# Two fused blocks in fp32: the second block's first products on unscaled x, with the tokens' factors applied to the results

### What is the reference?

```python
def rmsnorm_2(x, g):
    xf = x.astype(jnp.float32)
    y = xf * lax.rsqrt(jnp.mean(xf * xf, axis=-1, keepdims=True) + EPS)
    return (y * g.astype(jnp.float32)).astype(x.dtype)
...
    # end of the first block
    y = (jax.nn.gelu(gate, approximate=True) * val) @ w_down[l]
    x = x + rmsnorm(y, post_ffn_g[l])
...
    # start of the second block
    h = rmsnorm_2(x, norm_mix[l])
    (sb_q, sb_k, sb_v, sb_g,
     gla_q, gla_k, gla_v, gla_r, gla_g,
     sgu_u, sgu_v, sgu_g) = jnp.split(h @ w_in[l], IN_OFFSETS, axis=-1)
```

### What was edited?

The additions of y to x run over the first 1024 columns of both token blocks first. The first eight chunks of x, not multiplied by the tokens' factors, are then transposed and made into high and low parts. The other eight are transposed by TensorE between the first products of gla_qk. The first product waits for two low parts. The squares of x, the root and the reciprocal are spread among the pieces of gla_qk. For results of the kind T the factors are laid along the free axis by two matmuls (x_row), and VectorE multiplies by them when it evacuates, now both banks; for the kind tok the factor is a scale of one value per partition in the evacuation. y_tok and the gain are placed so that the parts of chunks 0 to 7 do not overwrite what is still read. One weight split of VectorE moves behind the additions. mix2 is not written for this norm any more. The waits of later phases are renumbered.

```diff
+        x_row = keep("x_row", [P, S])
         keep("spacer", [P, 16])
         hT_hi, hT_lo = region([("hT_hi", [P, KC, S], F32R), ("hT_lo", [P, KC, S], F32R)])
-        y_tok, ffn_gain = region([("y_tok", [P, NB, D], F32), ("ffn_gain", [P, D], F32)])
+        (y_all,) = region([("y_all", [P, 4, D], F32)])
+        ffn_gain, y_tok = y_all[:, 0, :], (y_all[:, 3, :], y_all[:, 1, :])
...
+        def x_bank(c):
+            pair = 2 - 2 * (GROUP["gla_qk"][0] % 2)
+            return bank[(4, 5, 6, 7, pair, pair + 1, 4, 5)[c // 2]][:, c % 2 * S:(c % 2 + 1) * S]
...
             root(5, 4, mean_ready, root_ready)
-            x_squares(5, 5)
-            root(6, 5, mean_ready, root_ready)
-            scale_part(mix2, x_tok, 6, lambda b, c: st(5)[:, b:b + 1])
-            act.wait_ge(fr_loaded, 32)
-            act.wait_ge(fr_done, 1)
-            act.activation(fr_hi[:, :, :], fr_raw[:, :, :], ACT.Copy).then_inc(fr_split_hi, 1)
-            phase(3)
-            g = GROUP["gla_qk"][0]
+            def x_chunks(chunks):
+                at = GAIN_AT["norm_mix_2"]
+                for c in chunks:
+                    if c % 2 == 0:
+                        act.wait_ge(tr_done, (3 * KC + c) // 2 + 1)
+                    ins = act.activation(hT_hi[:, c, :], x_bank(c), ACT.Copy, scale=gains[:, at + c:at + c + 1])
+                    if c % 2:
+                        ins.then_inc(hiT_done, 1)
+            def x_squares_of(c):
+                for b in range(NB):
+                    act.wait_ge(x_added, 5 + 2 * c + b)
+                    square(x_tok[:, b, c * D // 2:(c + 1) * D // 2], part_sq[:, b, c:c + 1], squares, junk2[:, 0:D // 2])
+            def x_side(j):
+                if j in (0, 1):
+                    x_chunks(range(8 + 4 * j, 12 + 4 * j))
+                if j == 2:
+                    x_squares_of(1)
+                if j == 3:
+                    root(6, 5, mean_ready, root_ready)
+                    act.wait_ge(fr_loaded, 32)
+                    act.wait_ge(fr_done, 1)
+                    act.activation(fr_hi[:, :, :], fr_raw[:, :, :], ACT.Copy).then_inc(fr_split_hi, 1)
+            x_chunks(range(8))
+            x_squares_of(0)
+            group(GROUP["gla_qk"][0], side=x_side)
+            g = GROUP["gla_v"][0]
+            act.wait_ge(rstd_ready, 6)
             group(g)
-            act.activation(gqk[:, 0, :, :].rearrange("p a b -> p (a b)"), out_of(g, 0), ACT.Copy, scale=HD ** -0.5).then_inc(banks_free, 1)
-            g = GROUP["gla_v"][0]
-            act.wait_ge(fr_done, 2)
-            act.wait_ge(r_one, 1)
-            act.activation(rT[0:16, :], bank[4][0:16, 0:S], ACT.Copy).then_inc(r_copied, 1)
-            group(g)
-            copy_out(gvv[:, 0, :], g)
+            copy_out(gvv[:, 0, :], g, scale=st(5)[:, 0:1])
...
-            dsts = [(sbq, 0), (sbq, 4), (sbk, 0), (sbk, 4)]
             for n in range(6):
                 g = GROUP["sb_q"][0] + n
                 group(g, side=lambda j, n=n: gla_side(4 * n + j // 2) if j % 4 == 0 else None)
-                if n < 4:
-                    copy_out(dsts[n][0][:, dsts[n][1]:dsts[n][1] + 2, :].rearrange("p a b -> p (a b)"), g)
-                else:
-                    copy_out(sbv[:, 0, W * (n - 4):W * (n - 3)], g)
+                if n >= 4:
+                    copy_out(sbv[:, 0, W * (n - 4):W * (n - 3)], g, scale=st(5)[:, 0:1])
...
             def both(dst, g, func):
                 for b in range(NB):
-                    copy_out(dst[b], g, b, func)
+                    copy_out(dst[b], g, b, func, st(5)[:, b:b + 1])
...
+            def token_out(dst, g):
+                dve.tensor_scalar(dst, out_of(g, 1), st(5)[:, 1:2], None, ALU.mult).then_inc(banks_free, 1)
...
                 for e in range(2):
                     g = GROUP["w_down"][e]
                     group(g, i, 48, side=last_glu if i + e == 0 else None,
-                          take=lambda g=g, e=e, i=i: gained_out(y_tok, ffn_gain, g, i, 4 + e, e))
-            residual(5, 4, y_tok, evacuated(GROUP["w_down"][3]), 18)
-            rstd(6, 5, 18, D)
-            scale_rows(mix2, x_tok, lambda b, c: st(5)[:, b:b + 1])
-            dve.wait_ge(fr_split_hi, 2)
-            dve.tensor_tensor(fr_lo[:, :, :], fr_raw[:, :, :], fr_hi[:, :, :].bitcast(F32), ALU.subtract).then_inc(fr_split_lo, 1)
-            phase(3)
+                          take=lambda g=g, e=e, i=i: gained_out(y_tok, ffn_gain, g, i, 4 + e, e),
+                          ahead=PLAN[g][1] - 1 if i + e == 2 else None)
+            dve.wait_ge(banks_free, evacuated(GROUP["w_down"][3]))
+            total_squares(4)
+            rstd(5, 4, 0, D)
+            def onto_rows(c, blocks):
+                cols = slice(c * D // 2, (c + 1) * D // 2)
+                for b in blocks:
+                    dve.scalar_tensor_tensor(out=x_tok[:, b, cols], in0=y_tok[b][:, cols], scalar=st(4)[:, b:b + 1],
+                                             in1=x_tok[:, b, cols], op0=ALU.mult, op1=ALU.add).then_inc(x_added, 1)
+            def x_chunks(chunks):
+                at = GAIN_AT["norm_mix_2"]
+                for c in chunks:
+                    if c % 2 == 0:
+                        dve.wait_ge(hiT_done, (3 * KC + c) // 2 + 1)
+                    dve.scalar_tensor_tensor(out=hT_lo[:, c, :], in0=x_bank(c), scalar=gains[:, at + c:at + c + 1],
+                                             in1=hT_hi[:, c, :].bitcast(F32), op0=ALU.mult, op1=ALU.subtract).then_inc(loT_done, 1)
+            def x_side(j):
+                if j in (0, 1):
+                    x_chunks(range(8 + 4 * j, 12 + 4 * j))
+                if j == 2:
+                    dve.wait_ge(squares, 18)
+                    total_squares(5, 2)
+                    dve.tensor_scalar(st(5), st(5), 1.0 / D, EPS, ALU.mult, ALU.add).then_inc(mean_ready, 1)
+                if j == 3:
+                    dve.wait_ge(root_ready, 6)
+                    dve.reciprocal(st(5), st(5)).then_inc(rstd_ready, 1)
+                    dve.wait_ge(fr_split_hi, 2)
+                    dve.tensor_tensor(fr_lo[:, :, :], fr_raw[:, :, :], fr_hi[:, :, :].bitcast(F32), ALU.subtract).then_inc(fr_split_lo, 1)
+                if j == 5:
+                    dve.wait_ge(row_spread, 1)
+                    dve.tensor_copy(x_row[:, :], bank[7][:, 0:S]).then_inc(row_ready, 1)
+                if j == 6:
+                    level_masks()
+            def rows_out(dst, g, b):
+                dve.tensor_tensor(dst, out_of(g, b).rearrange("p (a n) -> p a n", n=S),
+                                  x_row[:, :].unsqueeze(1).broadcast_to([P, 2, S]), ALU.mult).then_inc(banks_free, 1)
+            onto_rows(0, (0, 1))
+            x_chunks(range(2))
+            onto_rows(1, (0,))
+            x_chunks(range(2, 4))
+            onto_rows(1, (1,))
+            split(FIRST_PIECE[GROUP["gla_qk"][0]] + SLOTS - 2)
+            x_chunks(range(4, 8))
             def level_masks():
                 dve.wait_ge(second_dve, 19)
             g = GROUP["gla_qk"][0]
-            group(g, side=lambda j: level_masks() if j == 2 else None)
-            copy_out(gqk[:, 1, :, :].rearrange("p a b -> p (a b)"), g)
+            group(g, side=x_side)
+            dve.wait_ge(row_ready, 1)
+            dve.scalar_tensor_tensor(out=gqk[:, 0, :, :], in0=out_of(g, 0).rearrange("p (a n) -> p a n", n=S), scalar=HD ** -0.5,
+                                     in1=x_row[:, :].unsqueeze(1).broadcast_to([P, 2, S]), op0=ALU.mult, op1=ALU.mult
+                                     ).then_inc(banks_free, 1)
+            rows_out(gqk[:, 1, :, :], g, 1)
             g = GROUP["gla_v"][0]
+            dve.wait_ge(fr_done, 2)
+            dve.wait_ge(r_one, 1)
+            dve.tensor_tensor(rT[0:16, :], bank[4][0:16, 0:S], x_row[0:16, :], ALU.mult).then_inc(r_copied, 1)
+            dve.wait_ge(rstd_ready, 6)
             group(g)
-            copy_out(gvv[:, 1, :], g)
+            token_out(gvv[:, 1, :], g)
...
                 group(g, side=lambda j, n=n: gla_side(4 * n + j // 2) if j % 4 == 0 else None)
                 if n < 4:
-                    copy_out(dsts[n][0][:, dsts[n][1] + 2:dsts[n][1] + 4, :].rearrange("p a b -> p (a b)"), g)
+                    for b in range(NB):
+                        rows_out(dsts[n][0][:, dsts[n][1] + 2 * b:dsts[n][1] + 2 * b + 2, :], g, b)
                 else:
-                    copy_out(sbv[:, 1, W * (n - 4):W * (n - 3)], g)
+                    token_out(sbv[:, 1, W * (n - 4):W * (n - 3)], g)
...
-                            pe.wait_ge(loT_done, first * KC + max(k + 1, 4))
+                            pe.wait_ge(loT_done, first * KC + max(k + 1, ahead))
...
-            for n in (5, 6, 7, 8):
+            def x_chunks(chunks):
+                for c in chunks:
+                    for b in range(NB):
+                        ins = pe.transpose(x_bank(c)[:, b * P:(b + 1) * P], x_tok[:, b, c * P:(c + 1) * P], ident[:, :])
+                    if c % 2:
```

(44 more changed lines are left out.)

### What did one profiled run look like?

The page is one execution under the profiler, slowest core; times in us unless marked ns, Lnnn a source line. Parts: engine busy times, 40 slices in busy tenths (PEclk is TensorE's granted clock), DMA queues, the critical chain, the costliest instruction groups (busy, mean ns, idle before and its releaser), DMA issues.

```text
span 1680.9 us, 28894 instructions
## 1 busy us (share of the span) xinstructions
PE 1644.2 (98%) x11198; PEld 1501.7 (89%) x11198; DVE 1007.8 (60%) x1437; ACT 877.3 (52%) x1264; POOL 21.8 (1%) x46
## 2 busy tenths in 40 slices
PE   8999999999999999999999999989999999999996
PEld 8989998879999999999998888878998888898885
DVE  5566667556666666666664444473666455776565
ACT  6355557446555554554453444354434695655455
POOL 3000000000000000000000000010000000000000
PEclk9999999999999999999999999999999999999999
DMA  7654541554666666666665665556566547655641
GB/s 232 203 157 140 162 139 45 193 163 153 192 189 188 187 193 200 200 199 190 197 213 177 200 205 189 175 149 169 166 180 176 162 147 245 185 176 176 195 155 64
DMA packets 154574, 295.09 MB, mean 176 GB/s; under 512 B 13428, under 2 KB 15624, under 8 KB 153592
## 3 DMA queue, kind: packets, MB, share of 16 engines
q1 hardware_dynamic: 153512, 289.76, 55.7%
q0 software_dynamic: 944, 4.14, 0.7%
q10 hardware_dynamic: 32, 0.01, 0.0%
HBM read 291.51 MB, written 2.10 MB: 175 GB/s over the span
## 4 chain that ended last, share of the span: by engine, by line
PE 95%; DVE 2%; ACT 1%; issue 0%; DMA 0%; ACTq 0%; SPq 0%; DVEq 0%
PE bank L1487 29%; PE bank L1489 29%; PE bank L1488 29%; PE upper L1629 1%; PE upper L1632 1%; ACT junk L522 1%; PE upper L1543 1%; PE bank L1543 1%; PE upper L1646 1%; PE upper L1762 1%; DMA x_tok<-in_x 0%; PE upper L1659 0%; PE upper L1660 0%; PE upper L1806 0%; PE upper L1658 0%
## 5 line engine op out<-in xcount | busy, mean ns | idle before, releaser
L891 DVE TENSOR_TENSOR w_lo<-raw,w_hi 128x1024 fp32r<-128x1024 f32 (+1 forms) x548 | 654.5, 1209 | 530.5 <-ACT w_hi L464 529.0
L464 ACT ACTIVATE w_hi<-raw 128x1024 fp32r<-128x1024 f32 (+1 forms) x548 | 568.3, 1049 | 573.4 <-PE bank L1489 567.4
L1487 PE MATMUL bank<-hT_hi,w_hi 128*128 128x256 f32 x2272 | 632.0, 278 | 1.3 <-DVE hT_lo L922 1.3
L1488 PE MATMUL bank<-hT_lo,w_hi 128*128 128x256 f32 x2272 | 629.1, 277 | 0.0
L1489 PE MATMUL bank<-hT_hi,w_lo 128*128 128x256 f32 x2272 | 629.0, 277 | 0.0
L1487 PEld LDWEIGHTS bank<-hT_hi,w_hi 128*128 128x128 f32 x2272 | 427.0, 188 | 2.6 <-issue 1.7
L1488 PEld LDWEIGHTS bank<-hT_lo,w_hi 128*128 128x128 f32 x2272 | 427.5, 188 | 0.0
L1489 PEld LDWEIGHTS bank<-hT_hi,w_lo 128*128 128x128 f32 x2272 | 426.8, 188 | 0.0
L1487 PE MATMUL bank<-w_hi,hT_hi 128*128 128x512 f32 x672 | 264.7, 394 | 0.0
L1489 PE MATMUL bank<-w_hi,hT_lo 128*128 128x512 f32 x672 | 261.8, 390 | 0.0
L1488 PE MATMUL bank<-w_lo,hT_hi 128*128 128x512 f32 x672 | 261.5, 389 | 0.0
(11 more groups left out here) (347 smaller groups left out, 1080.1 us busy)
## 6 DMA issues: line engine op xcount, KB each, us to landing
raw<-in_w_in SPq DMA_DIRECT2D x180, 512.0 KB, 3.8
raw<-in_w_up SPq DMA_DIRECT2D x176, 512.0 KB, 4.5
raw<-in_w_down SPq DMA_DIRECT2D x80, 512.0 KB, 4.6
raw<-in_w_out SPq DMA_DIRECT2D x64, 512.0 KB, 4.3
raw<-in_w_xkv SPq DMA_DIRECT2D x16, 512.0 KB, 4.5
raw<-in_w_down SPq DMA_DIRECT2D x16, 256.0 KB, 3.1
raw<-in_w_xq SPq DMA_DIRECT2D x8, 512.0 KB, 3.9
raw<-in_w_xo SPq DMA_DIRECT2D x8, 512.0 KB, 4.6
```

The lines of the kernel that those rows point to most:

```text
L464: act.activation(w_hi[:, s, at:at + n], raw[:, s, 0:n], ACT.Copy).then_inc(hi_ready, 1)
L891: dve.tensor_tensor(w_lo[:, s, at:at + n], raw[:, s, 0:n], w_hi[:, s, at:at + n].bitcast(F32), ALU.subtract).then_inc(lo_ready, 1)
L1487: pe.matmul(o, l_hi, r_hi, start=start, stop=False, skip_group_check=True)
L1488: pe.matmul(o, l_hi, r_lo, start=False, stop=False, skip_group_check=True)
```

### What were the times without the change?

| what | value |
|---|---|
| runs, median (lowest to highest) | 1682.79 us (1681.10 to 1684.93) |
| the profiled execution's own time | 1682.97 us |
| its span in the trace | 1680.9 us |
| granted TensorE clock, mean | 0.995 |
| TensorE matmul busy | 1644.2 us (98%) |
| TensorE weight load busy | 1501.7 us (89%) |
| VectorE busy | 1007.8 us (60%) |
| ScalarE busy | 877.3 us (52%) |
| chain that ended last | PE 95%, DVE 2%, ACT 1% |

### What did the forecast say?

The prediction took a chain at the junction of the two blocks, not TensorE, as the bound; 7.7 - 2.2 - 0.4 - 0.3 = 4.8 us saved, taken as 5, gave 1677.7 us, range 1675.3 to 1680.6.

### Faster or slower?

New time over old: 0.9971, so close to no change.

The changed kernel takes 1677.99 us (median of seven runs, 1676.35 to 1679.08), the kernel before 1683.23 us in the seven runs beside them. The ratio is 0.9971, with a 95% interval of 0.9960 to 0.9982, so the change saves 5.2 us. A second comparison gave 1677.06 us against 1683.06 us, ratio 0.9961 (0.9947 to 0.9975). The profiled execution of the changed kernel took 1676.35 us, with a span of 1674.2 us.

The account below looks back on a forecast made before the run.

Parts of the forecast that it names:

- The bound: Junction of the two blocks: a chain binds, not TensorE; TensorE is busy behind it, so time saved reaches the end.
- The main cause: Gap of 16.0 us from last down product to first gla_qk product: first product comes 7.7 us earlier, about 1109.9.
- The transposes' start: Ahead of gla_qk: transposes await two additions (2.45 us), not four (4.90) plus norm work; start about 1107.1 instead of 1114.00.
- The moved split: VectorE at the last down product: one weight piece's split goes behind the additions, worth 0.9 us.
- The small tensor_scalar: VectorE in the gap: the 1.31 us instruction alongside GpSimd's setup comes earlier and may shrink, 0.5 us as mean guess.
- What is given back: Inside gla_qk: chunks 8 to 15 transposed between products, two times about 1.09 us; addition wait 0.4; spreading factors 0.3.
- The sum: Whole kernel: 7.7 us gained less 2.2, 0.4 and 0.3 gives 4.8 us, taken as 5.
- The number of low parts awaited: Before the first gla_qk product: two low parts (0.41 us each) instead of four; first transpose to product 2.8, not 3.58.
- The way to a slower kernel: From gla_qk on: loaded VectorE delivers weight pieces late, TensorE stalls 4 us, then 0.7 per group; 1687 us; slower 0.04.

### Why was the prediction right, and where a size was off?

**The bound.** The prediction said that the junction of the two blocks is bound by a chain, that TensorE does not wait for another engine behind it, and that what is saved there reaches the end. Right where the change acts: up to the first evacuation behind the first two groups of products, 61 us after the last down product, the changed kernel is 6.56 us shorter, and up to the scaling of the memory tokens, 352 us after it, 6.55. The words go too far in one respect. Up to there TensorE waits for no other engine; from there on it waits for VectorE a few times, 4.8 us in all in the kernel before (2.4 of it for transposes of the memory tokens) and 5.1 in the changed one.

**The main cause.** TensorE's gap between the last down product and the first product of the second block fell from 16.02 to 7.51 us, and 6.56 of the 8.51 us are kept (6.10 in a second trace); the whole kernel took 5.2 us less, and 6.0 in a second comparison. Runs that took the parts one at a time split it. With the weight split moved alone, in the kernel before, the gap fell to 13.95 us and the kernel took 1680.66 us against 1682.90. With the moved split and unscaled transposes too, but the norm's squares, sum, root and reciprocal still ahead of them, it was 12.05 us, and nothing was earned by it (1681.91 us), since the transposes of the second half, then among the products, gave it back. With the norm beside the products, but still all four additions ahead of the transposes, it was 9.96 us and the kernel took 1677.48 us. With half of the additions ahead of the transposes it was 7.51 us; that last step is shown in the gap, but not in the time of the whole kernel (1677.48 and 1678.28 us without it, 1677.99 and 1677.06 with it).

**The transposes' start.** The prediction let them begin 2.5 us after the additions do, where they began 7.99 us after. It was 2.54. It let the first product follow 2.8 us after the first transpose, instead of 3.58; it was 2.59.

**The moved split.** Priced at 0.9 us, it gave 0.95.

**The small tensor_scalar: the term that was too small.** The prediction saw it at 1.31 us beside GpSimd's setup work and put down 0.5 us "as a mean guess" for its running earlier. It took 0.17 us in the changed kernel, which is 1.14 us less. That is the larger part of the 0.8 us by which the measured gap (7.51) lies under the forecast one (8.3, from 1101.56 to the forecast start of the first product at 1109.9). The same instruction also took 0.17 us for the second norm in the kernel before, so the row to read was there.

**What is given back: somewhat too large.** The prediction had 2.9 us for the transposes between products, the wait for the last addition and the spreading of the factors. The trace gave 1.95, the second trace of the same kernel 2.42. The second is the fairer measure, as its products were as far apart as those of the kernel before (0.118 us on average), while they were closer in the first (0.115) without a known reason. Eight transposes last 1.04 to 1.09 us by their row but delay the next product by 0.79 us (0.85 for the first eight without their wait), since matmuls overlap in the pipeline; about 0.08 us more are lost at the product behind each interruption. The wait was 0.27 us instead of 0.4. The spreading, 0.36 us, was near the 0.3 of the forecast.

**The sum.** Both errors went one way: 5 us were forecast, 6.6 us were measured where the change acts, and 6.1 in the second trace; the difference between these two is the closer spacing, which the change is not shown to cause. That the time agrees more closely than the terms do, 1677.99 us for a forecast 1677.7, is in part luck: the median of the kernel before in the comparison was 1683.23 us, not the 1682.79 from which the prediction started, and executions of one kernel spread over 3 us and more.

**The number of low parts awaited.** The prediction counted two low parts less as 0.8 us. That fits the 0.99 us by which the time from first transpose to first product fell. In the changed order the wait is worth more: with four awaited the gap was 9.49 us and the kernel took 1679.93, because VectorE makes an addition between the second and the third.

**The way to a slower kernel.** It would have been weight pieces coming late from a VectorE that evacuates both banks. It did not show: in the groups behind gla_qk the doubled evacuation (1.29 us instead of 0.69) moved no evacuation's start by more than 0.01 us relative to gla_v's, and TensorE's list of waits has none for a weight piece from the first product of the second block on.

### What carries over to other kernels?

A linear factor of a row can be taken out of a product's input and put on its output, but it is not the multiplication saved that pays: look for what else stood ahead of the input only to make the factor, and check that it can really run beside the products. Before such a rebuild, read what the engine that must answer first is doing when the bottleneck stops: one split of 1.23 us moved behind the additions gave 2.2 of the 5 to 6 us. And when work is put between matmuls, price it by the spacing of starts around such work in the trace, not by the length of its row, and count the product behind it too.

### What did the runs show of the hardware?

A VectorE instruction of 128x2 values took 1.31 us when it met a run of seven short GpSimd instructions that only write (memset, iota). GpSimd's timeline of the kernel before:

```profile
1104.16 0.33 POOL L431 MEMSET inter<- 17x256 f32 x1
...
1105.23 0.22 POOL L437 MEMSET ones_neg<- 128x128 f32 x1
1105.60 0.29 POOL L440 TENSOR_SCALAR_AFFINE_SELECT sb_neg<-sb_neg 128x128 f32<-128x128 f32 x1
```

The tensor_scalar began at 1104.17, 0.01 us after the first memset, and ended at 1105.48, 0.03 us after the last one. In all the other kernels it was over before GpSimd's first memset and took 0.17 us. The reverse shows in the kernel with the split moved alone, whose additions ran from 1102.26 to 1107.20. Its GpSimd timeline:

```profile
1102.49 0.33 POOL L431 MEMSET inter<- 17x256 f32 x1
...
1103.57 0.22 POOL L437 MEMSET ones_neg<- 128x128 f32 x1
1103.94 0.96 POOL L440 TENSOR_SCALAR_AFFINE_SELECT sb_neg<-sb_neg 128x128 f32<-128x128 f32 x1 [0.15 <-POOL ones_neg L437]
1104.85 1.27 POOL L442 TENSOR_SCALAR_AFFINE_SELECT sb_one<-sb_one 128x128 f32<-128x128 f32 x1
```

An affine_select, which reads and writes, took 0.29 us while VectorE had a reciprocal or nothing, and 0.96 to 1.27 us beside the additions (1.35 once in the kernel before), about the length of one addition; the next began as it ended. The memsets and iotas in the same stretch, however, took 0.33 to 0.22 us beside the additions as in the kernel before, and the four additions 4.94 us instead of 4.90. So the two engines did not simply take turns here: additions held up the GpSimd instructions that read, and not those that only write, while the tensor_scalar lasted as long as a whole run of seven that only write, and not as one of them. The Trainium skill says in "SBUF — State Buffer", section "SBUF: two separate sides", that the pair of ports which the two engines share is an exclusive lock between a GpSimd instruction and a VectorE instruction that either is in a mode using two ports or has two inputs in SBUF, the latter only against a GpSimd instruction that reads SBUF; the one that starts first has the pair for its whole length, and the other blocks. The additions have two inputs in SBUF, and these traces agree: 0.96 to 1.27 against 0.29 us for the affine_selects, and memsets as long as before. For the tensor_scalar, 1.31 against 0.17 us, the rule would ask for the mode with two ports, which no run here shows. That the memsets and iotas caused the 1.31 us is inferred from this coincidence; no run moved GpSimd's work alone.

The granted clock over the gap was 0.89 in the kernel before and 1.00 in the changed one, in the windows of the two:

```profile
1101.56:1117.58 16.02, 9.46 (x72) 7.79 (x71) 13.80 (x25) 10.89 (x26) 5.44 (x14) 0.89 0.40 129
1117.58:1140.43 22.85, 22.85 (x196) 22.81 (x195) 17.63 (x39) 11.34 (x17) 0.00 (x0) 1.00 0.54 158
```

```profile
1101.11:1108.62 7.51, 5.64 (x49) 4.58 (x47) 5.39 (x10) 3.48 (x11) 5.07 (x14) 1.00 0.63 203
```

In the kernel before, TensorE had nothing to do from 1102.44 to 1107.35 us, and part of the gap was at 1.2 GHz (0.50 granted from 1108 to 1110 us); by the products it was back at 2.4 GHz. The changed kernel also has 24 filling matmuls right behind the last down product where the kernel before has 8, and its longest wait ahead of the transposes is 1.1 us instead of 4.9. In all traces with 24 of them the gap ran at 1.00, also where it was 12.05 us long; in the two kernels with 8 it ran at 0.89 and 0.88. No run changed this number alone. That lower clock cost nothing here, since the transposes and the products of gla_qk ran at 1.00 in both kernels. The stretches at the lower clock that cost time lie elsewhere and are not the same from one execution to the next.
